# A recurrence phase walked by a hardware loop instead of straight code, and block-edge values stored by a strided DMA instead of a transpose

**Profiler page.** One profiled execution on the slowest core, in us unless ns is written; L12 is line 12 of the kernel. 1 busy time (PEld: TensorE's weight loads), 2 busy tenths in 40 slices (PEclk: granted clock), 3 DMA queues, 4 the chain that ended last, 5 costly groups with the idle time before them and its releaser, 6 DMA issues. The chain is left out here.

```text
span 4821.7 us, 101272 instructions
## 1 busy us (share of the span) xinstructions
PE 4445.6 (92%) x41064; PEld 3554.3 (74%) x41064; DVE 2323.6 (48%) x2861; ACT 1671.1 (35%) x3190; POOL 776.4 (16%) x596
## 2 busy tenths in 40 slices
PE   5999999996999999979999999997888888889999
PEld 5888888885888888855555555557778887778877
DVE  4444444444444444436777766663444444442222
ACT  3222222223222222226666565563333333331111
POOL 2110111112111111100000000002444444420122
PEclk9999999997999999989999999998999999999999
DMA  2333333332333333343443343322222222245653
GB/s 72 107 112 112 112 107 112 112 111 65 114 112 112 115 109 114 111 119 70 81 86 73 66 84 80 62 53 78 79 73 73 73 73 73 73 134 173 199 173 131
DMA packets 487011, 480.44 MB, mean 100 GB/s; under 512 B 260610, under 2 KB 370818, under 8 KB 480914
## 3 DMA queue, kind: packets, MB, share of 16 engines
q1 hardware_dynamic: 475154, 450.36, 34.1%
q10 hardware_dynamic: 11520, 25.17, 1.5%
HBM read 305.48 MB, written 169.93 MB: 99 GB/s over the span
## 5 line engine op out<-in xcount | busy, mean ns | idle before, releaser
L1551 POOL TENSOR_TENSOR off<-NT,tri 128x512 f32<-128x512 f32 x198 | 246.1, 1273 | 1767.7 <-ACT NT L1462 1767.7
L1144 DVE TENSOR_TENSOR_SCAN kept<-keep,kept 128x512 f32<-128x512 f32 (+1 forms) x448 | 436.6, 975 | 116.5 <-ACT keep L1108 83.1
L1108 ACT ACTIVATE keep<-z 128x512 f32<-128x512 f32 (+3 forms) x704 | 346.6, 506 | 359.2 <-PE z L1040 349.8
L1050 PE MATMUL turned<-t_identity,kept 128*128 128x128 f32 (+1 forms) x2432 | 380.8, 279 | 71.6 <-DVE kept L1144 71.6
L1116 ACT COPY w<-turned 128x512 f32<-128x512 f32 (+4 forms) x704 | 364.8, 528 | 106.8 <-PE turned L1050 100.5
L1050 PEld LDWEIGHTS turned<-t_identity,kept 128*128 128x128 f32 (+1 forms) x2432 | 285.5, 136 | 146.3 <-DVE kept L1144 86.3
L1078 PE MATMUL acc<-w,dv 128*64 128x512 f32 (+4 forms) x1280 | 381.3, 559 | 0.0
L1141 DVE TENSOR_TENSOR_SCAN kept<-keep,hidden 128x512 f32<-128x512 f32 (+3 forms) x256 | 287.5, 1123 | 174.3 <-ACT keep L1108 174.0
L1521 DVE TENSOR_TENSOR X<-even,eye 128x256 f32<-128x256 f32 x330 | 140.0, 424 | 436.3 <-PE even L1408 434.3
L1039 PE MATMUL z<-k_high,q_parts 128*128 128x512 f32 (+3 forms) x704 | 310.1, 441 | 33.4 <-DMA k_low<-scr_k_lo 28.6
L1482 ACT COPY T<-odd 128x512 f32<-128x512 f32 x264 | 154.5, 585 | 434.7 <-PE odd L1426 434.7
(11 more groups left out here) (491 smaller groups left out, 10604.0 us busy)
## 6 DMA issues: line engine op xcount, KB each, us to landing
w_raw0A<-in_w_main SPq DMA_DIRECT2D x42, 512.0 KB, 3.7
w_raw0B<-in_w_main SPq DMA_DIRECT2D x42, 512.0 KB, 3.6
w_raw1A<-in_w_main SPq DMA_DIRECT2D x41, 512.0 KB, 3.9
w_raw1B<-in_w_main SPq DMA_DIRECT2D x41, 512.0 KB, 3.8
KB<-scr_kb SPq DMA_DIRECT2D x33, 512.0 KB, 3.7
AR<-scr_ar SPq DMA_DIRECT2D x33, 512.0 KB, 3.3
y_raw<-scr_y SPq DMA_DIRECT2D x64, 256.0 KB, 4.6
merge<-scr_merge SPq DMA_DIRECT2D x64, 256.0 KB, 5.7
```

The costliest lines, as they stand in the source:

```text
L1050: mm = pe.transpose(turned[num % TB][0:size, P * r:P * r + P], kept[g % 2][:, src:src + size], t["identity"][:, :])
L1108: act.activation(keep[num % KB][:, 0:size], z[num % ZB][:, 0:size], ACT.Sigmoid, scale=-DH ** -0.5).then_inc(keep_done, 1)
L1144: dve.tensor_tensor_scan(dst, data, data, kept[g % 2][:, end:end + 1], ALU.mult, ALU.bypass).then_inc(scanned, 1)
L1551: pool.tensor_tensor(out, a, b, op).then_inc(s[name], 1)
```

**Timings so far.**

- median of 3 runs: 4823.5 us (4813.69 to 4823.85)
- profiled execution: 4823.5 us, span 4821.7 us, granted TensorE clock 0.975
- busy over the span: PE 92%, PEld 74%, DVE 48%, ACT 35%, POOL 16%
- stretch 20 to 1050 us (projection, first half): PE busy 994.75 of 1030 us
- stretch 1050 to 1980 us (projection, second half, most): PE busy 882.93 of 930 us
- stretch 3280 to 4100 us (recurrence): PE busy 715.26 of 820 us, PEld 650.27, DVE 366.35, POOL 335.35, ACT 283.17; 19296 matmuls
- one chunk of the recurrence: 29.27 us (the product `off` of GpSimd starts at 3447.49 and next at 3476.76)

**Reference program.**

```python
def reference(x, ...):
    h = jnp.concatenate([meta, x], axis=1)
    hn = _rms_norm(h, pre_norm_g[l])
    proj = hn @ w_in[l]
    u_rwkv, g_rwkv, q_sb, k_sb, v_sb, g_sb, merge_logits = _split(proj, IN_SIZES)
    y_rwkv = _rwkv7_time_mix(u_rwkv, ...) * jax.nn.silu(g_rwkv)
    o_sb = _stick_breaking_attention(q, k, v)
    y_sb = ... * jax.nn.silu(g_sb)
    mixed = gate_rwkv * (y_rwkv @ w_proj_rwkv[l]) + gate_sb * (y_sb @ w_proj_sb[l])
    h = h + _rms_norm(mixed @ w_out[l], post_norm_g[l])
    return h[:, N_META:]

def _rwkv7_step(state, inputs):          # one step for each token, in order
    r, decay, kk, a, k, v = inputs
    sa = jnp.einsum("bhvk,bhk->bhv", state, kk)
    state = (state * decay[:, :, None, :] - sa[..., None] * (kk * a)[:, :, None, :]
             + v[..., None] * k[:, :, None, :])
    return state, jnp.einsum("bhvk,bhk->bhv", state, r)
```

**Patch.** Two parts. In the projection phases the turned copy of the edge values goes: TensorE's transpose, ScalarE's copy, the tile `edge` and two semaphores. The DMA that stored `edge` now reads the 8 columns of `v_raw` in place, 128 x 8 single elements of 4 bytes with the order of the axes swapped on the way, and the first copy of the next pass into that buffer waits for this DMA instead of the transpose. In the recurrence, `walk` writes out the bodies 0 to 5 and 30 to 35 as before, and the 24 bodies between become a hardware loop of 8 passes with three bodies each on every engine; there the counts, and the addresses in DRAM, come from the loop's register.

```diff
@@ -378,9 +376,9 @@
                         store_staged(k, BGS, "gates", D)
                     if j == BM1:
                         e0 = 0 if opening else PAIRS
-                        sp.wait_ge(edge_out, k + 2)
-                        sp.sem_inc(sp_go, 1)
-                        sp.dma_start(scratch["v_edge"][e0:e0 + PAIRS, rows(k)], edge[:, :]).then_inc(edge_sent, 16)
+                        sp.dma_start(scratch["v_edge"][e0:e0 + PAIRS, rows(k)].rearrange("i p -> p i"),
+                                     v_raw[:, 1 + EDGE:1 + EDGE + P * (PAIRS - 1) + 1:P],
+                                     allow_slow_non_contiguous=True).then_inc(edge_sent, 16)
                         for g, (at, size) in enumerate(SG):
                             now(sp, vst_out, k, g)
                             sp.sem_inc(sp_go, 1)
...
@@ logits
                     pe.wait_ge(up_in, 16 * k + 16)
-                    pe.wait_ge(edge_out, k + 1)
                     past(pe, bonus_done, k, G - 1)
...
-            def turned_edges(k):
-
-                now(pe, bonus_done, k, G - 1)
-                evacuated(pe, k, AT[BVS] + G - 1)
-                pe.transpose(low_bank[0:PAIRS, 0:P], v_raw[:, 1 + EDGE:1 + EDGE + P * (PAIRS - 1) + 1:P],
-                             t["identity"][:, :]).then_inc(edge_pe, 1)
-
...
                         if j == BGS and g == 0 and G == 3:
                             turned_values(k, 2)
-                    if j == BGS:
-                        turned_edges(k)
...
@@ raw_copy
                 if g == 0 and b == BR:
                     past(act, dv_done, k, G - 1)
-                    act.wait_ge(edge_pe, k + 1)
+                    sent_all(act, edge_sent, k, 1)
...
-            def edges_out(k):
-                act.wait_ge(edge_pe, k + 2)
-                sent_all(act, edge_sent, k, 1)
-                act.copy(edge[:, :], low_bank[0:PAIRS, 0:P]).then_inc(edge_out, 1)
-
...
                 for j in (BM0, BM1):
                     for g, (at, size) in enumerate(RG):
-                        if j == BM0 and g == 0:
-                            edges_out(k)
                         to_stage(k, j, g, size, ACT.Sigmoid)
...
@@ -1209,7 +1188,12 @@
         def walk(eng, body):
 
 
-            for n in range(NCH + 3):
+            for n in range(PEELED):
+                body(n, n % 3, n // 3)
+            with eng.Fori(0, (NCH - PEELED) // 3 - 1) as i:
+                for b in range(3):
+                    body(PEELED + b + 3 * i, b, PEELED // 3 + i)
+            for n in range(NCH - 3, NCH + 3):
                 body(n, n % 3, n // 3)
 
         def inside(n, back, first=0):
```

More of the change, by code:

```diff
@@ L223, in project_phase @@
         stage = [sb(f"stage{b}", [P, 512]) for b in range(RING)]
-        edge = sb("edge", [PAIRS, P])
         bank = [ctx.enter_context(nc.psum_tensor(f"pp{b}{half.name}", [P, 512], F32)) for b in range(RING)]
@@ L241, in project_phase @@
         parted, dv_done, ql_sent, edge_sent = s_("parted"), s_("dv"), s_("ql_sent"), s_("edge_sent")
-        edge_pe, edge_out = s_("edge_pe"), s_("edge_out")
         sent = [s_(f"sent{b}") for b in range(RING)]
@@ L478, in _ @@
             pe.sem_inc(vst_pe, G)
-            pe.sem_inc(edge_pe, 1)
             pe.wait_ge(low, 1)
@@ L589, in turned_out @@
                 act.copy(vst[g][0:width, :], sum_bank[0:width, 0:P * count]).then_inc(vst_out, 1)
-            def edges_out(k):
-                act.wait_ge(edge_pe, k + 2)
-                sent_all(act, edge_sent, k, 1)
-                act.copy(edge[:, :], low_bank[0:PAIRS, 0:P]).then_inc(edge_out, 1)
             for s in (sig_done, exp_done, sq_done, root_done, vt_out, vst_out):
                 act.sem_inc(s, G)
-            act.sem_inc(edge_out, 1)
             act.wait_ge(preset, 2)
```

**Estimate beforehand.** TensorE was taken to bound both the projection and the recurrence. Jumps 17, register operations 17 and transposes saved 6 summed to 17 + 17 - 6 = +28 us: 4851 us, range 4816 to 4905 us.

**Outcome.** Slower: a run takes 1.5% more time than it did.

The changed kernel took 4890.1 us in the median (4881.2 to 4901.3), the kernel before 4821.7 us beside it: a ratio of 1.0146, with a 95% interval from 1.0119 to 1.0172, so 68 us slower. Measured again among the experiments, it took 4866.7 us against 4812.8 us: 1.0124 (1.0104 to 1.0144), 54 us by the medians and 60 us by the ratio. The execution that the profile shows took 4856.4 us, at the low end: its rows show where the time goes, and not all of it.

What follows compares the result with a forecast made beforehand.

Steps and rivals of the forecast that it cites:

- The direction: Whole kernel: slower by over 0.2% with chance 0.71, within 0.2% 0.19, faster by over 0.2% 0.10.
- the main mechanism: Recurrence loop: code streams in during the recurrence, and a jump back breaks that stream; seven jumps, 17 us.
- The price of a jump: Recurrence loop: each jump back priced at the longest issue gap, 2.4 us; seven jumps, 17 us.
- The price of the register operations: Recurrence loop: counts need register operations ahead of some 33 TensorE waits a body; 0.7 us over 24 bodies, 17 us.
- Half exposed: Register operations: 1.4 us a body if all were exposed; most run while the array works, half taken, 0.7 us.
- The edge store: Projections: the transpose leaves TensorE sixteen times, at most 6 us less; the new DMA, about 3 us, stays off the path.
- unless small elements cost several times the mean: Edge store: condition under which its DMA, overwritten 24.8 us after the issue, would not stay off the path; no size.

**Why the prediction had the direction but not the size.**

The whole change cost 68 us (54 to 60 us when measured again), and 28 us were forecast. The main cause is the loop: with the recurrence's loop alone the kernel took 4846.6 us against 4809.5 us, 1.0080 (1.0066 to 1.0093), about 38 us. With the edge store alone it took 4822.6 us, 1.0023 (1.0010 to 1.0036), about 11 to 13 us more.

**The direction** was right, and so was the main mechanism, that a jump back breaks the stream of code. Each of the seven jumps leaves TensorE without work for 3.4 us in the mean (24.0 us in seven waits of the loop alone). The Trainium skill, page "Runtime: NRT & Kernel Launch", section "Instruction fetch mechanics", says that a taken branch to code outside the window that was fetched ahead stalls until a DMA has brought that code. The trace agrees: 3.4 us, and in the whole execution 276 packets of code with seven jumps, 271 with three, 267 with one and 263 in straight code.

**The price of a jump, 2.4 us, was too low; this is the first term that was mis-sized.** It was taken from the longest gap in straight code. A jump pauses for 3.4 us, and afterwards TensorE runs at 1.2 GHz for a while: in the 3 us after one pause the granted clock was 0.53, and eight transposes took 1.94 us instead of 1.09 us. With the loop alone the chunks with a jump had a granted clock of 0.87 to 0.95 (the same chunks of straight code 0.95 to 1.00), and the same matmuls of the recurrence were busy for 858.7 us instead of 840.1 us. These seven chunks took 37.1 us in the mean, where the 24 chunks of that stretch had taken 30.0 us in straight code: 49 us more. A part comes back, since the seventeen chunks between took 29.2 us, 14 us less together; why they were faster wasn't separated. Loops with one, three and seven jumps were 16, 27 and 38 us slower than straight code by the ratios: 3.6 us for each jump, 25 us for seven, where 17 us were forecast. Each of the three has an interval of some 7 us to either side, so that this slope alone doesn't exclude 2.4 us; what the forecast left out, the longer pause and the slower clock behind it, the profile shows.

**The price of the register operations, 17 us, was too high.** They do stand in TensorE's queue (776 of them on one line, 32 to 37 ns each, 25 us in all), but with 66 us more of such work the loop took only about 10 us longer, give or take 10 us. By this rate the 25 us cost 4 us, and at most 8 us. Half exposed was a guess; about 15% was measured. That the loop came to 38 us where 17 + 17 = 34 us were forecast is luck: one term was too low, one too high. Of the 38 us, 25 go with the jumps and 4 with the registers; the other 9 or so are open. The intervals of the three loops don't exclude that they are nothing, but in the loops with three jumps and with one, the chunks without a jump took 30.7 and 30.4 us in the mean against 30.0 us in straight code, so something small seems to go with every body. Whether that is register work, at a higher rate than the added work had, is not shown.

**The edge store was forecast as 6 us saved, and cost about 12 us: the step that fails outright.** The transposes did leave TensorE. But the new DMA was priced at the mean packet, 46 ns in the stretch that was read, and its elements of 4 bytes took 324 ns each, seven times as long: 21 us for a store instead of 3 us, an estimate from the share of the queue. The Trainium skill, page "DMA: Bandwidth & Descriptors", section "Specifications", asks for 512 bytes or more in a transfer for the full rate, and says that shorter ones are done by reading, changing and writing back. The trace agrees that small ones are dear (324 ns for an element, 55 ns for the mean packet of the kernel before); how they are done no run here shows. The prediction named this condition, "unless small elements cost several times the mean", and gave it no time.

**How the store costs its 12 us is shown in part.** The forecast looked only at the next pass, which overwrites the buffer that the store reads. The profile of the changed kernel shows ScalarE waiting 26 us in five passes for that, and 5.3 us of it reach TensorE as waits for ScalarE. With the elements copied to a tile of their own these waits of TensorE are gone, and yet the time did not fall clear of the noise: the whole change took 1.0131 (1.0114 to 1.0147) of the time before with that tile and 1.0124 (1.0104 to 1.0144) without it, the edge store alone 1.0014 (0.9999 to 1.0028) and 1.0023 (1.0010 to 1.0036). The overwriting is thus not the main cost, though several us of it lie within these intervals.

What all five profiles with the new store have, with and without that tile, is a longer wait at the end of each half of the projection, where no next pass hides the store. The stores issued right behind the last edge store landed late: SyncE's queue waited for them 1.9 us after the first half and 6.6 us after the second in the changed kernel, and not at all before. Ahead of the first products of the second half and of attention TensorE stood idle for 33.6 us together (14.4 and 19.2), in the other four kernels with the store for 27.8 to 31.7 us, and in the five without it for 22.9 to 23.5 us. So the small packets do hold up the transfers behind them, for 4 to 11 us. How these parts and the transposes saved add up to the 12 us is open; a store of fewer elements was not run.

**The rest of the 68 us** is open as well. The two parts add to 1.03%, and the whole change measured 1.46% first and 1.24% when measured again, with intervals that overlap (1.19% to 1.72%, 1.04% to 1.44%). Whether the parts do more harm together, or more on one chip than on another, wasn't separated.

**What to carry to other kernels.**

In this kernel a hardware loop was cheap where its code needn't come in again. Look at the instruction queue of the profile: the projection loop jumps without a packet of code between 300 and 1000 us, and TensorE shows no wait there, while the recurrence's loop, which fetched 75 packets in four passes, pays 3.4 us of pause and a slower TensorE at each jump. So a body as large as this one is better written out, or looped over with few jumps. Price a DMA of single elements by its packets and at the price of small ones, not at the mean of the queue; look at the end of the phase too, where every store must have landed; and before an engine's wait in a profile is taken for the cost, remove it and measure.

**What the runs showed of the hardware.**

The pause of TensorE at a jump costs twice here: after one of 3.44 us without work the granted clock stood at 0.53 for the next 3 us, where it had been 1.00. A pause that looks small in the waits thus also shows as longer busy time of the same matmuls, 18.5 us over the recurrence with the loop alone.

Single elements of 4 bytes in a store took some 324 ns of packet time each, an estimate from the growth of the queue's share (34.1% to 40.7% of 16 engines with 16,384 packets more), against 55 ns for the mean packet of the kernel before, and at the end of a phase SyncE's queue waited up to 6.6 us for the stores issued behind them.

In the projection loop, with passes of 124 us, no code came in between 300 and 1000 us: the queues of the kernel before in that stretch are one line, with no instruction queue beside it:

```profile
q1 hardware_dynamic: 88400, 74.14, 35.4%
```

In the recurrence with the loop alone the same table, over four passes (3626 to 4005 us), has the second line too; straight code fetched 73 packets in the same stretch:

```profile
q1 hardware_dynamic: 32064, 25.17, 23.5%
q8 instruction: 75, 1.23, 1.3%
```
